# Twenty products of the tile of ones, put on TensorE ahead of its first wait for data

## The chip, the cores and the metric

The kernel runs on one core of a Trainium2 chip. The metric is the device time of one launch in microseconds (us), and lower is better. Three runs of the kernel before took 1052.41, 1053.14 and 1054.65 us; the median is 1053.14 us.

## What is computed

The reference is a small transformer of four layers on 256 latent and 256 context tokens of width 1024, in f32. The first block has two layers with adaptive normalisation: a condition vector passes through a silu and a 1024x3072 matrix for each layer, which gives a shift, a scale and a gate for each feature. The first of these layers mixes with spatial gating and differential attention, the second with latent attention. The second block has two layers with block attention, top-k attention, forgetting attention and a gated merge. For this change only the very start matters:

```python
shift_l, scale_l, gate_l = adaln_terms(c, ada_w[li], ada_b[li])          # silu(c) @ ada_w + ada_b
shift_c, scale_c, gate_c = adaln_terms(c_ctx, ada_w[li], ada_b[li])
xl = rms_norm(h_lat, norm_w[li]) * (1.0 + scale_l[:, None, :]) + shift_l[:, None, :]
xc = rms_norm(h_ctx, norm_w[li]) * (1.0 + scale_c) + shift_c
# then xl @ w_in and xc @ w_in
```

## The kernel before, in words

Everything is written out by hand: each engine has its own list of instructions and waits on semaphores; each engine and each queue works in order.

**Weights.** SyncE (SP) issues all large transfers in one order (L751 to L805): the identity matrix, the four tiles of x and ctx (512 KB each), then four times two "quanta" of the condition weights (L773, two transfers of 512 KB each) and one weight chunk (L762, 512 KB), then the further chunks. A condition quantum has four buffers, a raw chunk has four as well; a transfer waits until its buffer is free (for a raw chunk: until VectorE has split the chunk four before it). ScalarE turns a raw chunk into its upper part `w_hi` (L844), VectorE subtracts to get the rest `w_lo` (L1346), and every projection is three products in the fast f32 format (L2093 to L2095).

**Small vectors.** Nine short transfers on ScalarE's queue (L904) bring the condition vectors, norms and biases as rows of one tile.

**POOL** sets four small constants, the tile for the condition (L815), the 128x128 tile `ones` (L816, semaphore `ones_set`) and two epsilons.

**TensorE's list at the start** (L2237 to L2290). It waits for the identity and the nine vector rows, transposes those rows (L2239), waits for `ones_set`, and for the four tiles of x. Then come, in this order: `turn_x(0)` to `turn_x(2)`, each four transpositions of 128x128 (L2265) into one of two banks, which ScalarE copies out (L865); `condition(0)`, eight products of 128x32 by 128x256 in f32 on the first quantum (L2188; the profile shows sixteen instructions), in two halves of four that each wait for a transfer; `turn_x(3)`; `spread(0, 4)`, four products in f32 that spread the reciprocal roots of the norm over all partitions (L2232; the profile shows eight instructions), which wait for VectorE's column (its last step L1367); `condition_turn(0)`, two transpositions (L2204); `condition(1)`, `turn_x(4)`, `condition_turn(1)`, `turn_x(5)`, `turn_x(6)`, `condition(2)`, `turn_x(7)`; and then the first projection, `value_part("av", ...)`, with the remaining condition quanta between its pieces.

**VectorE** squares the tiles of x, makes the reciprocal roots (L1365 to L1367), finishes each condition quantum (L1487, L1488), forms the scale (L1493), and then makes the scaled tiles of x one by one (L1410), with `w_lo` (L1346) and `h_lo` (L1420) among them. ScalarE makes `h_hi` (L859). The first scaled tile needs the conditions 0 and 1 and the spread roots.

`bank(0)` is the first of three accumulation banks of the projections, free until the first projection writes it with a start flag. `ones` is otherwise read by `sum_squares`, much later.

Of the kernel before, what the change touches and what calls it, by code (L numbers as in the profile page):

```python
# [25 lines left out]
P = 128  # L26
# [143 lines left out]
CB = C0 + C1  # L170
NADA = 3 * KT
ADA_COLS = 256
ADA_FIRST, ADA_ALL, NADA_RAW = 8, 24, 4

ADA_QUANTUM = [4, 0, 5, 1, 6, 2, 7, 3] + list(range(ADA_FIRST, ADA_ALL))
# [4 lines left out]
def ada_pair(j):  # L180

    return ADA_FIRST + 2 * j, ADA_FIRST + 2 * j + 1
# [232 lines left out]
def build_program(nc, t, out):  # L415

    with ExitStack() as ctx:
        def sb(name, shape, dt=F32):
            return ctx.enter_context(nc.sbuf_tensor(name, shape, dt))
# [4 lines left out]
        def sem(name):  # L424
            return ctx.enter_context(nc.semaphore(name))


        with nc.sbuf_tensor("ada_raw", [P, NADA_RAW, KT, ADA_COLS], F32) as ada_raw:
            pass
# [8 lines left out]
        ones = sb("ones", [P, P])  # L438
# [102 lines left out]
        ones_set, eps_set, lam_set = sem("ones_set"), sem("eps_set"), sem("lam_set")  # L541
# [51 lines left out]
        def bank(g):  # L593
            return pj[:, g % NBANK, :]
# [63 lines left out]
        def ada_bank(n):  # L658

            return (sc[:, 1, :], ac[:, :])[n % 2]  # L660
# [88 lines left out]
        def _(sp):  # L749
# [14 lines left out]
            def load_ada(n):  # L764
# [3 lines left out]
                q = ADA_QUANTUM[n]  # L768
                c0 = ADA_COLS * (q % 12)
                src = t["ada_w"][q // 12].rearrange("(k p) m -> p k m", p=P)[:, :, c0:c0 + ADA_COLS]  # L770
                for half in range(2):
# [55 lines left out]
        def _(act):  # L827
# [53 lines left out]
            def ada_evacuate(n):  # L881

                act.wait_ge(ada_summed, n + 1)
                if n >= 2:
                    act.wait_ge(ada_turned, n - 1)
                nc.scalar.activation(ada_rows[:, n % 2, :], ada_bank(n)[:, 0:ADA_COLS], ACT.Copy).then_inc(ada_copied, 1)

# [281 lines left out]
            for lay in range(LAYERS_2):  # L1169
# [40 lines left out]
                def h_turned(use):  # L1210
                    kind, i = TR2[use]
                    at = TB + lay * NT2 + use
                    src = tr[:, (TB + use) % 2, :]
                    if kind == "misc":
                        turned(at, wf, src[:, 0:2 * N_FEW].rearrange("p (i c) -> p i c", i=2))
                    elif kind == "cf":
                        turned(at, decay_rest[0:N_DECAY, :], src[0:N_DECAY, 0:SEQ])
                    elif kind == "mt":
                        _, tiles, hi, _ = merge_turned(lay, *i)
                        if lay == LAST and i == (1, 1):  # L1220
                            split_hi(pos(B2_IN + 3, LAST))
                        act.wait_ge(tr_done, at + 1)
                        nc.scalar.activation(hi, tiles, ACT.Copy, scale=0.5).then_inc(tr_free, 1)
                    else:
                        if i >= 4:
                            act.wait_ge(pv2_done, lay * NDUO + i // 4)
                        turned(at, soft_t[i % 4], src[:, 0:384])
# [856 lines left out]
        def _(pe):  # L2084
# [92 lines left out]
            def condition(n):  # L2177

                if n >= 2:
                    pe.wait_ge(ada_set, n - 1)  # L2180
                condition_sums(n, ada_bank(n)[:, 0:ADA_COLS]).then_inc(ada_summed, 1)

            def condition_sums(n, sums):

                for half in range(2):
                    pe.wait_ge(ada_in[half][n % NADA_RAW], 16 * (n // NADA_RAW + 1))
                    for c in range(4):
                        last = nc.tensor.matmul(sums[32 * c:32 * c + 32, :], cond32[:, 4 * half + c, :],  # L2188
                                                ada_raw[:, n % NADA_RAW, 4 * half + c, :], start=half == 0, stop=half == 1)
                return last  # L2190

            def condition_pair(j):
# [3 lines left out]
                for e, n in enumerate(ada_pair(j)):  # L2196
                    last = condition_sums(n, bank(g)[:, ADA_COLS * e:ADA_COLS * e + ADA_COLS])
                last.then_inc(proj_done, 1)
# [35 lines left out]
                last.then_inc(rs_set, 1)  # L2234


            pe.wait_ge(ident_in, 16)  # L2237
            pe.wait_ge(vec_in, 16 * 9)
            nc.tensor.transpose(tr[:, 0, 0:V_END], vec_rows[0:V_END, :], const[0:V_END, K_ID:K_ID + V_END]).then_inc(tr_done, 1)  # L2239
            pe.wait_ge(ones_set, 1)  # L2240
            for n in range(4):
                pe.wait_ge(x_in[n], 16)
            def value_part(name, j, e, tiles=range(4)):
# [180 lines left out]
            for n, src in enumerate((rs_t, scr[:, HALVED % 2, :], scr[:, (HALVED + 1) % 2, :])):  # L2424
                for i in range(2):
                    last = nc.tensor.matmul(ctx_sums[:, i:i + 1], src[:, SEQ + P * i:SEQ + P * i + P], ones[:, 0:1],
                                            start=(n == 0 and i == 0), stop=False)
# [46 lines left out]
            for s in range(L1_IN):  # L2474
# [4 lines left out]
                if s < L1_IN:  # L2479
# [8 lines left out]
                    elif s == LAT_SLOT:  # L2488
# [3 lines left out]
                        for i in range(4):  # L2492
                            last = nc.tensor.matmul(kv_sums[:, i:i + 1], scr[:, 0, P * i:P * i + P], ones[:, 0:1], start=(i == 0),
                                                    stop=(i == 3))
# [10 lines left out]
                    elif s == 3:  # L2505
                        project(C0 + s, part=(0.0, 0.75))
                        pe.wait_ge(ctx_col, 1)
                        for i in range(2):
                            last = nc.tensor.matmul(ctx_rows[:, P * i:P * i + P], col[:, 2, 2 + i:3 + i].broadcast_to([P, P]),
                                                    ident, start=True, stop=True)  # L2510
# [251 lines left out]
```

## Time and profile before

| What | us |
|---|---|
| median of three runs | 1053.14 |
| lowest and highest of the three | 1052.41, 1054.65 |
| the profiled execution, its own time | 1054.13 |
| its span, first to last instruction | 1051.9 |
| TensorE busy in it | 1031.1 |

The profile is one execution. PE is TensorE's matmul, PEld its weight load, DVE VectorE, ACT ScalarE, POOL GpSimd, SP SyncE; a "q" behind a name is the queue on which an engine issues. A matmul's duration runs from its start to its modelled end, so that products in a row overlap in the records, and the distance from start to start is shorter than one duration. PEclk is the granted clock of TensorE as a share of 2.4 GHz, as far as records of it exist. "Idle before" with an arrow names what ended the idle time. L12 is line 12 of the kernel before.

### The profile page before, as it was taken

Reading aid. Unit: us, or ns where it says so; the run is one execution under the profiler, and the core shown is the slowest. Engines: PE = TensorE matmul, PEld = TensorE weight load, DVE = VectorE, ACT = ScalarE, POOL = GpSimd, SP = SyncE. Lnnn points to the kernel's source line nnn. Section 1 sums busy time; section 2 is a strip of 40 time slices with the busy share of each in tenths; the row PEclk is TensorE's granted clock in tenths of the full one; section 3 lists DMA queues with packets and bytes.
Section 4 is the critical chain, followed back from the end, with each engine's and each line's share of the span. In section 5 each row is a group of like instructions: output and inputs, shape, how many; then the busy total and the mean of one; then the engine's idle time right before and its main releaser. Section 6 shows DMA issues by size and latency. Waiting matters only on the chain.

```text
span 1051.9 us, 17822 instructions
## 1 busy us (share of the span) xinstructions
PE 1031.1 (98%) x6745; PEld 880.1 (84%) x6745; DVE 734.1 (70%) x1569; ACT 592.4 (56%) x1188; POOL 2.6 (0%) x10
## 2 busy tenths in 40 slices
PE   5999999999999999999999999999999999999997
PEld 3677777788996779999898988889989898888886
DVE  4635477786687767798689775658797788665565
ACT  3534245553364556668667664445578767655444
POOL 0000000000000000000000000000000000000000
PEclk9999999999999999999999999999999999999999
DMA  9898661223342225565455556666465456555662
GB/s 324 268 341 258 187 212 42 79 63 100 85 116 80 72 62 142 145 181 141 134 147 160 152 166 188 194 184 181 138 162 161 129 146 166 156 168 178 185 216 82
DMA packets 203693, 165.39 MB, mean 157 GB/s; under 512 B 7116, under 2 KB 172728, under 8 KB 203608
## 3 DMA queue, kind: packets, MB, share of 16 engines
q1 hardware_dynamic: 203088, 163.28, 53.0%
q8 instruction: 54, 0.88, 0.4%
q0 software_dynamic: 192, 0.66, 0.2%
q10 hardware_dynamic: 328, 0.32, 0.1%
q14 instruction: 31, 0.25, 0.1%
HBM read 163.18 MB, written 1.05 MB: 156 GB/s over the span
## 4 chain that ended last, share of the span: by engine, by line
PE 90%; DVE 6%; ACT 2%; issue 1%; DMA 0%; ACTq 0%; DVEq 0%
PE pj L2093 24%; PE pj L2095 23%; PE pj L2094 23%; DVE w_lo L1346 2%; PE tr L2675 1%; PE pj L2188 1%; PE ac L2455 1%; PE tr L2321 1%; PE ac L2605 1%; PE sc L2441 1%; PE sc L2309 1%; PE ac L2335 1%; ACT w_hi L844 1%; PE sc L2444 1%; PE ac L2608 0%
## 5 line engine op out<-in xcount | busy, mean ns | idle before, releaser
L1346 DVE TENSOR_TENSOR w_lo<-raw,w_hi 128x1024 fp32r<-128x1024 f32 (+2 forms) x258 | 309.4, 1202 | 151.5 <-ACT w_hi L844 150.5
L844 ACT ACTIVATE w_hi<-raw 128x1024 fp32r<-128x1024 f32 (+2 forms) x258 | 267.6, 1040 | 97.0 <-PE pj L2095 89.8
L2093 PE MATMUL pj<-h_hi,w_hi 128*128 128x256 f32 (+1 forms) x960 | 296.8, 309 | 0.5 <-DVE m_lo L1752 0.2
L2095 PE MATMUL pj<-h_hi,w_lo 128*128 128x256 f32 (+1 forms) x960 | 290.5, 303 | 0.0
L2094 PE MATMUL pj<-h_lo,w_hi 128*128 128x256 f32 (+1 forms) x960 | 290.3, 302 | 0.0
L2093 PEld LDWEIGHTS pj<-h_hi,w_hi 128*128 128x128 f32 x960 | 183.2, 191 | 15.3 <-issue 7.4
L2095 PEld LDWEIGHTS pj<-h_hi,w_lo 128*128 128x128 f32 x960 | 183.1, 191 | 7.2
L2094 PEld LDWEIGHTS pj<-h_lo,w_hi 128*128 128x128 f32 x960 | 183.3, 191 | 6.4
L2093 PE MATMUL pj<-w_hi,h_hi 128*128 128x512 f32 x344 | 137.5, 400 | 0.5 <-DVE h_lo L1420 0.5
L2095 PE MATMUL pj<-w_hi,h_lo 128*128 128x512 f32 x344 | 134.2, 390 | 0.0
L2094 PE MATMUL pj<-w_lo,h_hi 128*128 128x512 f32 x344 | 134.2, 390 | 0.0
L2093 PEld LDWEIGHTS pj<-w_hi,h_hi 128*128 128x128 f32 x344 | 64.6, 188 | 17.3 <-issue 4.9
L2095 PEld LDWEIGHTS pj<-w_hi,h_lo 128*128 128x128 f32 x344 | 64.6, 188 | 13.9
L2094 PEld LDWEIGHTS pj<-w_lo,h_hi 128*128 128x128 f32 x344 | 64.7, 188 | 12.1
L2093 PE MATMUL pj<-m_hi,w_hi 128*128 128x256 f32 (+1 forms) x160 | 51.5, 322 | 1.1 <-DVE work L1766 0.8
L2095 PE MATMUL pj<-m_hi,w_lo 128*128 128x256 f32 (+1 forms) x160 | 50.4, 315 | 0.0
L2094 PE MATMUL pj<-m_lo,w_hi 128*128 128x256 f32 (+1 forms) x160 | 50.4, 315 | 0.0
L865 ACT ACTIVATE prob_t<-tr 128x512 f32<-128x512 f32 (+2 forms) x56 | 26.2, 518 | 41.9 <-PE tr L2321 40.3
L2093 PE MATMUL pj<-w_hi,m_hi 128*128 128x512 f32 x104 | 40.8, 392 | 0.0
L2095 PE MATMUL pj<-w_hi,m_lo 128*128 128x512 f32 x104 | 40.5, 390 | 0.0
L2094 PE MATMUL pj<-w_lo,m_hi 128*128 128x512 f32 x104 | 40.5, 389 | 0.0
L2093 PEld LDWEIGHTS pj<-m_hi,w_hi 128*128 128x128 f32 x160 | 30.4, 190 | 4.9 <-DVE work L1766 1.7
(386 smaller groups left out, 1487.4 us busy)
## 6 DMA issues: line engine op xcount, KB each, us to landing
raw<-in_w_in_dram SPq DMA_DIRECT2D x152, 512.0 KB, 3.8
ada_raw<-in_ada_w_dram SPq DMA_DIRECT2D x48, 512.0 KB, 8.4
raw<-in_even_w_in_dram SPq DMA_DIRECT2D x28, 512.0 KB, 6.6
raw<-in_w_branch_dram SPq DMA_DIRECT2D x24, 512.0 KB, 3.5
raw<-in_w_out_dram SPq DMA_DIRECT2D x16, 512.0 KB, 4.4
raw<-in_odd_w_in_dram SPq DMA_DIRECT2D x11, 512.0 KB, 3.9
raw<-in_even_w_out_dram SPq DMA_DIRECT2D x8, 512.0 KB, 3.9
raw<-in_odd_w_out_dram SPq DMA_DIRECT2D x8, 512.0 KB, 3.9
```

Of the source, the lines that this page charges most:

```text
L844: last = nc.scalar.activation(hi, src, ACT.Copy)
L865: nc.scalar.activation(dst, src, ACT.Copy).then_inc(tr_free, 1)
L1346: last = nc.vector.tensor_tensor(lo, src, hi.bitcast(F32), ALU.subtract)
L2093: nc.tensor.matmul(dst, lh, rh, start=first, stop=False)
L2094: nc.tensor.matmul(dst, lh, rl, start=False, stop=False)
L2095: return nc.tensor.matmul(dst, ll, rh, start=False, stop=final)
L2188: last = nc.tensor.matmul(sums[32 * c:32 * c + 32, :], cond32[:, 4 * half + c, :], ada_raw[:, n % NADA_RAW, 4 * half + c, :], start=half = ...
L2309: nc.tensor.matmul(sc[:, a, unit_cols(u)], q_e[rows, h, P * i:P * i + P], k_e[rows, h, keys], start=True, stop=True).then_inc(sc_done, 1)
L2321: last = nc.tensor.transpose(tr[:, use % 2, P * j:P * j + P], src[:, P * j:P * j + P], ident)
L2335: last = nc.tensor.matmul(ac[:, P * i:P * i + P], prob_t[:, u % 2, P * j:P * j + P], v_e[:, n, P * h:P * h + P], start=(j == 0), stop=(j = ...
L2441: nc.tensor.matmul(sc[:, e, :], qn_o[:, 2 * hp + e, q], kn_o[:, 2 * hp + e, :], start=True, stop=False)
L2444: last = nc.tensor.matmul(sc[:, e, :], qr_o[rows, hp, q], kr_o[rows, :], start=False, stop=True)
```

## The change

The wait for `ones_set` goes from behind the first transposition to the head of TensorE's list. Behind it come twenty products of the tile of ones with itself (128x128 by 128x128 in f32, one call of `matmul` each), which write the first 128 columns of `bank(0)`; nobody reads the result. The rest of the list follows unchanged.

```diff
--- before.py
+++ after.py
@@ -170,6 +170,8 @@
 CB = C0 + C1
 NADA = 3 * KT
 ADA_COLS = 256
+
+N_WARM = 20
 ADA_FIRST, ADA_ALL, NADA_RAW = 8, 24, 4
 
 ADA_QUANTUM = [4, 0, 5, 1, 6, 2, 7, 3] + list(range(ADA_FIRST, ADA_ALL))
@@ -2234,10 +2236,12 @@
                 last.then_inc(rs_set, 1)
 
 
+            pe.wait_ge(ones_set, 1)
+            for _ in range(N_WARM):
+                nc.tensor.matmul(bank(0)[:, 0:P], ones[:], ones[:], start=True, stop=True)
             pe.wait_ge(ident_in, 16)
             pe.wait_ge(vec_in, 16 * 9)
             nc.tensor.transpose(tr[:, 0, 0:V_END], vec_rows[0:V_END, :], const[0:V_END, K_ID:K_ID + V_END]).then_inc(tr_done, 1)
-            pe.wait_ge(ones_set, 1)
             for n in range(4):
                 pe.wait_ge(x_in[n], 16)
             def value_part(name, j, e, tiles=range(4)):
```

## Rows read from the trace of the kernel before

**Rows 1.** The page: TensorE's share, the queue that fetches code, the chain by engine.
```profile
PE 1031.1 (98%) x6745; PEld 880.1 (84%) x6745; DVE 734.1 (70%) x1569; ACT 592.4 (56%) x1188; POOL 2.6 (0%) x10
...
q8 instruction: 54, 0.88, 0.4%
...
PE 90%; DVE 6%; ACT 2%; issue 1%; DMA 0%; ACTq 0%; DVEq 0%
```

**Rows 2.** Timeline of the start: start us, us, what [idle before it, releaser].
```profile
0.98 0.20 POOL L816 MEMSET ones<- 128x128 f32 x1
...
9.53 0.41 PE L2239 MATMUL tr<-const,scr 108*128 108x108 f32 x1 [9.53 <-DMA scr<-in_c_kv_norm_w_dram]
```

**Rows 3.** Single durations by line, ns min/median/max, in stretches before and after 15.5 us.
```profile
L2265 PE MATMUL tr<-const,work x12: 421/421/474, 9.9 to 12.4; 128*128 128x128 f32 x12
...
L2265 PE MATMUL tr<-const,work x12: 272/273/329, 17.7 to 19.5; 128*128 128x128 f32 x12
...
L2232 PEld LDWEIGHTS sc<-const,col x8: 189/190/311, 15.3 to 16.2; 128*128 128x128 f32 x8
L2232 PE MATMUL sc<-const,col x8: 275/275/292, 15.5 to 16.3; 128*128 128x128 f32 x8
```

**Rows 4.** Timeline of TensorE, 14 to 18 us.
```profile
14.61 1.09 PE L2265 MATMUL tr<-const,work 128*128 128x128 f32 x4
15.52 1.07 PE L2232 MATMUL sc<-const,col 128*128 128x128 f32 x8
...
16.74 1.07 PE L2188 MATMUL ac<-ada_raw,cond 128*32 128x256 f32 x16
17.74 0.66 PE L2265 MATMUL tr<-const,work 128*128 128x128 f32 x4
```

**Rows 5.** Three transfers by line: ns to issue, issue time, us from issue to landing.
```profile
L773 SPq DMA_DIRECT2D ada_raw<-in_ada_w_dram x1: 769/769/769, 3.7 to 3.7; - x1
...
DMA to landing us min/median/max: 9.0/9.0/9.0
...
L773 SPq DMA_DIRECT2D ada_raw<-in_ada_w_dram x1: 572/572/572, 5.8 to 5.8; - x1
...
DMA to landing us min/median/max: 9.9/9.9/9.9
...
L762 SPq DMA_DIRECT2D raw<-in_even_w_in_dram x1: 1974/1974/1974, 15.2 to 15.2; - x1
...
DMA to landing us min/median/max: 9.3/9.3/9.3
```

**Rows 6.** The chain that ended last, 12 to 20 us: start us, us, what.
```profile
12.81 1.87 PE sc L2188 x16
...
17.81 0.59 PE tr L2265 x4
...
19.46 0.87 DVE ntmp L1410 x2
```

**Rows 7.** Timeline of VectorE, ScalarE and SyncE's queue, 13 to 46 us.
```profile
13.48 0.16 DVE L1367 SCALAR_TENSOR_TENSOR col<-col 128x4 f32<-128x4 f32 x1
...
26.18 1.05 ACT L844 ACTIVATE w_hi<-raw 128x1024 fp32r<-128x1024 f32 x1
...
44.05 1.23 DVE L1346 TENSOR_TENSOR w_lo<-raw,w_hi 128x1024 fp32r<-128x1024 f32 x1 [2.02 <-ACT w_hi L844]
...
45.30 0.37 SPq L762 DMA_DIRECT2D raw<-in_even_w_in_dram  x1
```

**Rows 8.** Windows: us, busy us (count) of PE, PEld, DVE, ACT, POOL, PEclk, DMA, GB/s.
```profile
22.00:45.30 23.30, 22.52 (x159) 15.16 (x158) 14.43 (x39) 10.17 (x20) 0.00 (x0) 1.00 1.03 316
```

**Rows 9.** Windows of the end, TensorE alone: us, busy us (count), PEclk, DMA, GB/s.
```profile
1040.00:1045.20 5.20, 5.20 (x24) 1.00 0.00 0
1045.40:1049.70 4.30, 0.00 (x0) 1.00 0.34 127
1049.80:1051.90 2.10, 0.00 (x0) 0.50 0.60 227
```

## The prediction

> **What bounds the kernel now.** I read the page first: TensorE is busy for 98% of the span and carries 90% of the chain that ended last [rows 1]. So time taken off TensorE counts, but only if nothing later gives it back. The added products lie in the first microseconds, so the question is what happens before about 50 us. The timeline of the start shows that the tile of ones is set at 0.98 + 0.20 = 1.2 us, and that TensorE's first instruction starts at 9.53 us, after the last row of the vectors has landed [rows 2]. TensorE has nothing to do for these 8.3 us.
>
> The single instructions then tell of the clock. The clock column of the windows says 1.00 for the middle of the run, but in the first microseconds no rate fits that: a 128x128 transposition takes 421 ns between 9.9 and 12.4 us and 273 ns after 17.7 us [rows 3]; four take 1.09 us at 14.61 and 0.66 us at 17.74 [rows 4]. The change falls into the spreading products: the first takes 292 ns and the others 275, the first weight load 311 ns and most others 190 [rows 3]. So the granted clock was at its lower level (1.2 GHz) from the first instruction to about 15.5 us, and at the upper one (2.4 GHz) from there: it rose 6.0 us after TensorE began to work almost without a pause. That low stretch is what the change can shorten.
>
> **The change, part by part.** *The wait for the ones* moves to the head of TensorE's queue. It is met at 1.2 us, long before anything behind it could run at 9.53 us [rows 2]; where it stood it was long met. Cost: nothing. No DMA is issued or moved; no queue of SP, ACT or POOL is touched.
>
> *Twenty products.* One call is not one instruction here: the spreading is four calls and the profile counts eight matmuls, a condition sum is eight calls and sixteen matmuls, while twelve transpositions are twelve [rows 3, 4]. A true f32 product is two matmuls, so the change adds 40 matmuls and 40 weight loads. Nearest row: the spreading products, same shape and type, eight in 1.07 us at the high clock: (1.07 - 0.275)/7 = 0.114 us from one matmul to the next [rows 3, 4], and twice that, 0.227 us, at the low clock. If the clock rises 6.0 us after the start, as in the trace, that is at 7.2 us: 26 matmuls are done by then, 14 are left at 0.114 us, 1.6 us, and with a tail of 0.2 the last ends at **9.0 us**. Bounds: all at the high clock 40 x 0.114 = 4.6 us, end at 5.8 us; all at the low clock 40 x 0.227 = 9.1 us, end at 10.5 us with its tail. I take 9.0, because the row gives the rise as well as the rate; 9.5 us is only passed if the clock rises after 8.5 us. So the products lie in TensorE's idle 8.3 us and cost nothing; with that cover gone they cost 1.0 us (a rival below). Code: 80 of some 13,500 instructions more, 0.6% of the 0.88 MB that the instruction queue fetches [rows 1]; counted as nothing, hidden by the same idle time.
>
> They write a corner of the first projection bank, whose next writer is TensorE itself, with a start flag. Nobody waits for that.
>
> *What a high clock at 9.53 us is worth.* Halving the low stretch gives 6.0/2 = 3.0 us. But two landings stand in it. The second half of the first condition sum needs a transfer issued at 3.7 us that took 9.0 us: 12.7 us [rows 5]. In the chain that sum ended at 12.81 + 1.87 = 14.68 us [rows 6]; at the high clock its second half takes some 0.6 us (a whole sum takes 1.07 us there [rows 4]), so it ends at 13.3. The spreading needs the column of reciprocal roots, which VectorE has at 13.48 + 0.16 = 13.6 us whatever TensorE does [rows 7]; after one turn of x (0.66) it runs at 14.0 to 15.0 us. The second condition sum needs the transfer issued at 5.8 us, landing 9.9 us later at 15.7 us [rows 5]: it ends at 16.3 instead of 17.81 us [rows 6]. **1.5 us** are left, and what follows, to the first scaled tile at 19.46 us [rows 6], was at the high clock before, so 1.5 us pass on.
>
> *Whether they last.* From 22 to 45.3 us the DMA engines are full (share 1.03) [rows 8], so landings there do not move. The nearest to bind is the second weight chunk: issued at 15.2, landed 9.3 us later at 24.5 us, used by ScalarE at 26.18 us [rows 5, 7]: 1.7 us of slack for 1.5 us of shift. It fits, barely. At 45.30 us the next weight transfer is issued just as VectorE ends its split (44.05 + 1.23 = 45.28 us) [rows 7]; from here transfers follow the computation and move with it. So the 1.5 us reach the end.
>
> *Whether the clock holds through the pause.* From 9.0 to 9.5 us TensorE has nothing to do. The trace has one fall: the last product is at 1045.2 us, the clock is 1.00 until 1049.7 and 0.50 after [rows 9], some 4.6 us later. A pause of 0.5 us is far shorter, and even one from 5.8 us (3.7 us) is.
> The Trainium skill, "TensorE: Matmul & The Clock Gate", section "HAM oscillation — how this bites in real kernels", says that a wait for data inside TensorE's work can send the clock back down, which speaks against a warm-up ahead of a wait; by that rule the gain would be nil if the products ended early enough.
>
> **The sum.** The profiled execution took 1054.13 us around a span of 1051.9 us; it lies 0.99 us above the median of the runs, 1053.14 us (1052.41 to 1054.65). For it the sum gives 1054.13 - 1.5 = 1052.6 us, and against the median 1053.14 - 1.5 = 1051.6 us. Part of the 0.99 us may be a clock that rose later there than in a median run, in which case the median has less to win: I take 1.3 us, **1051.8 us**. A measurement can tell about 0.2%, 2.1 us, from no change, so the forecast is a gain too small to be sure of.
> The same page, section "What's actually happening", says that what watches TensorE's activity does not start with the kernel, so that the moment of the rise differs between executions; the runs shown differ by 2.2 us, and by that rule the profiled 6.0 us are one draw.
>
> **The rivals.**
> - *More than 1.5 us.* The full halving, 3.0 us, if the landings of [rows 5] do not bind as I read them or later waits shorten too: 1050.1 us. Against: those transfers are issued before TensorE does anything, and the engines are full.
> - *Nothing.* The gain is taken back before 45.3 us by a landing (the slack of 1.7 us is thin), or the clock falls in the pause and the low stretch stands as before: 1053.1 us. For: full DMA engines. Against: the late uses of landed data.
> - *Slower.* The products outlast the wait: the clock does not rise on them (all operands are ones), all 40 run at the low clock, the first transposition starts at 10.5 instead of 9.5 us, and the low stretch lasts 6.0 us from there. It decides from a rise later than 8.5 us, or from 8.3/40 = 0.21 us for each matmul on average, which 0.227 is above. Everything shifts by 1.0 us: 1054.1 us. If besides nothing overlapped (0.311 + 0.42 = 0.73 us each at the low clock), it would be over 20 us. Against: the rows' rise after 6.0 us of work, and weight loads beside matmuls in each group.
>
> **How the numbers follow.** Forecast: 0.68. More than 1.5 us: 0.10. Nothing: 0.14. Slower: 0.08. Below 1051.03 us (faster by over 0.2%) lie most of the second case, 0.09, and, with a scatter of 0.8 us for a median, 0.12 of the first: 0.21. Above 1055.25 us lies only the case without overlap and some scatter: 0.03. Within 0.2%: 0.76. The range is the forecast with its scatter, from the edge of the larger gain to the case of nothing: 1050.5 to 1053.4 us.
>
> **What would show it.** In the changed kernel: 40 matmuls from 1.2 us, 0.22 us from one to the next at first and 0.11 at the end, over by 9.0 us; the first transposition of the vectors still at 9.5 us; those between 9.9 and 12.4 us at 273 instead of 421 ns; the first condition sum ending near 13.3 and the second near 16.3 us, the first scaled tile near 18.0 us, and the weight transfer of 45.30 us near 43.8. Still 421 ns there would mean that the clock fell or never rose. Products after 9.5 us mean the slow case; a first scaled tile at 18 us with an unchanged transfer at 45.3 us would say that the DMA engines take the gain back.

## The result and the profile after

The changed kernel took 1054.67 us (median of 21 runs, 1053.50 to 1056.77) beside 1053.14 us for the kernel before in as many runs: a ratio of 1.0019, 95% interval 1.0013 to 1.0025. A gain of 1.3 us was forecast, a loss of about 1.5 us came, and the time lies above the range. A second comparison of the same kernel gave 1.0018 (1.0008 to 1.0028). The ratio itself is within the 0.2% that the prediction set as the bound of "no change", but 21 runs on each side tell it from 1. The ratios compare all runs of both kernels and lie near the quotients of the mean times (here 1055.13 and 1053.18 us), not of the medians: by the means the loss is 1.95 us.

From here on "before" is the kernel before, "after" the changed one; lines of after have numbers larger by 2 to 4. The profiled execution of after took 1054.58 us around a span of 1052.8, against 1051.9 before: 0.9 us more. Its page, with TensorE's busy time and the chain, answers to [rows 1]:

```profile
PE 1036.8 (98%) x6785; PEld 885.5 (84%) x6785; DVE 734.1 (70%) x1569; ACT 592.4 (56%) x1188; POOL 2.6 (0%) x10
...
q8 instruction: 54, 0.88, 0.3%
...
PE 88%; DVE 6%; DMA 2%; ACT 2%; issue 1%; SPq 1%; ACTq 0%; DVEq 0%
```

Nothing in the page explains a loss: the added 5.7 us of TensorE's busy time are about what the products take (6.29 us in the timeline below), the code queue still moved 54 packets, and new are only the 2% of the chain that now hang on a DMA (0% before) and the 1% on SP's queue.

The timeline of after (start us, us, what, [idle before it, releaser]), first to 19 us, answers to [rows 2, 4, 6]:

```profile
1.24 6.29 PE L2241 MATMUL pj<-ones 128*128 128x128 f32 x40 [1.24 <-POOL ones L818]
8.85 0.28 PE L2244 MATMUL tr<-const,scr 108*128 108x108 f32 x1 [1.32 <-DMA scr<-in_c_kv_norm_w_dram]
...
17.66 0.87 DVE L1412 SCALAR_TENSOR_TENSOR ntmp<-x_t,amod,sc 128x256 f32<-128x256 f32 x2
```

Up to here the forecast holds. The 40 products end at 7.5 us, ahead of the vectors (here 8.85 us). They stand 0.22 us apart until 4.5 us and 0.11 us from there, so the clock rose at 4.5 and not 7.2 us. The transpositions run at 273 ns from the first on. The first scaled tile is at 17.66 us, where [rows 6] has 19.46: 1.8 us gained. The 0.3 us above the forecast are not the clock's: the second half of the first condition sum starts at 12.36 us, as its transfer lands, where the forecast took 12.7 us from the trace before. In this execution the data came that much earlier. Then, in the same timeline:

```profile
18.34 0.64 PE L2190 MATMUL sc<-ada_raw,cond 128*32 128x256 f32 x8 [0.40 <-DMA ada_raw<-in_ada_w_dram]
...
20.58 0.64 PE L2190 MATMUL sc<-ada_raw,cond 128*32 128x256 f32 x8 [1.61 <-DMA ada_raw<-in_ada_w_dram]
...
22.10 0.63 PE L2096 MATMUL pj<-w_lo,h_hi 128*128 128x512 f32 x1
22.53 0.63 PE L2097 MATMUL pj<-w_hi,h_lo 128*128 128x512 f32 x1
```

The third condition sum waits for its second half: TensorE is idle from 18.98 to 20.58 us. The chain names the transfer (start us, us, what):

```profile
10.32 10.22 DMA ada_raw<-in_ada_w_dram
20.54 0.04 issue
20.58 0.64 PE sc L2190 x8
```

It was issued at 10.32 us and landed 10.2 us later; before, the same transfer was issued at 10.79 us and landed at 20.1. So most of the 1.8 us go into this landing, which even came 0.4 us later than before: the first product of attention's values starts at 21.56 us, that of before at 22.01, so 0.45 us are left. Right behind, at 21.6 us, the clock falls, as the windows show (us, TensorE busy (count), granted clock, DMA share, GB/s):

```profile
18.20:21.60 3.40, 1.66 (x21) 1.00 1.09 345
21.70:25.00 3.30, 3.30 (x13) 0.50 1.08 363
25.10:45.00 19.90, 19.90 (x147) 1.00 1.01 308
```

Between 18.2 and 21.6 us, ahead of the fall, TensorE is busy for 1.66 us. In the same stretch of before it was busy for 2.72 us, and no fall came:

```profile
18.20:21.60 3.40, 2.72 (x29) 1.00 1.10 348
```

During the 3.4 us at the lower clock the products of attention's values run 0.43 us apart instead of 0.23. At 25 us after is 0.1 us behind before, and at 50 us 0.15: the whole gain is gone. The weight transfer of 45.30 us is issued at 45.44, where 43.8 was forecast; the prediction had named an early first scaled tile with this transfer unmoved as the sign that the gain is taken back.

The rest of the loss comes at 66 us. The last quarter of the pair of condition products waits for its transfer:

```profile
64.32 1.50 PE L2190 MATMUL pj<-ada_raw,cond 128*32 128x256 f32 x24
66.34 0.64 PE L2190 MATMUL pj<-ada_raw,cond 128*32 128x256 f32 x8 [0.53 <-DMA ada_raw<-in_ada_w_dram]
```

In before the same four quarters follow each other without a wait, as one group, and 0.43 us apart:

```profile
64.16 1.93 PE L2188 MATMUL pj<-ada_raw,cond 128*32 128x256 f32 x32
```

The landing came at 66.3 us in after and at 64.8 in before. From there after stays 0.85 to 0.9 us behind to its end: its last product starts at 1045.78 us, that of before at 1044.93. What lies between the two landings is a packet of the queue that fetches TensorE's code. In 57 to 62 us the DMA view of after has one, and that of before has none there (its next is at 64.9 us, behind the landings):

```profile
q1 hardware_dynamic: 1577, 1.77, 106.7%
q8 instruction: 1, 0.02, 1.4%
```

```profile
q1 hardware_dynamic: 1653, 1.77, 108.8%
```

The first two lines are of after, the third is all that before has. 1.4% of 16 engines' time in 5 us is 1.1 us on one DMA engine, for 16 KB, in a stretch in which all engines are full. The transfers beside it show the price. The transfer for which the pair's last quarter waits takes 8.7 or 8.8 us from issue to landing in the six profiles of this document without a fetch between 58 and 62 us, and 9.6 to 10.3 us in the eight with one (8.7 in before, 10.1 in after). After has its fetches at 17.8, 37.3 and 59.0 us where before has them at 28.5, 43.6 and 64.9: as I read it, 80 more instructions ahead of everything bring each block's end, and so the next fetch, to an earlier place in the work (a run with 256 more, below, bears this out). Twice the new place is in front of a landing for which TensorE waits: at 59.0 us (the pair) and at 17.8 us (second half of the third sum). The latter shows in the transfer's own time, over the profiles below. In after, its repeat and the kernel with a fill below, with fetches at 17.8, 17.9 and 17.6 us, it is 10.2, 10.4 and 10.5 us, and TensorE waits 1.6 and 1.8 us in the first two (the fill covers the third). In the eleven other profiles it is 9.3 or 9.4 us, and the wait 0.8 us at most. With the fetch at 18.8 us (20 thin calls) it is 9.3 us, and the next transfer, issued at 11.7 us, takes the 10.3. The same transfer in the kernel "2 wide at x" below:

```profile
L775 SPq DMA_DIRECT2D ada_raw<-in_ada_w_dram x1: 1417/1417/1417, 10.6 to 10.6; - x1
...
DMA to landing us min/median/max: 9.3/9.3/9.3
```

There the wait is half as long and the clock does not fall in the profile.

The Trainium skill, "Runtime: NRT & Kernel Launch", section "Instruction fetch mechanics", says that code comes in blocks of 16 KiB (256 instructions) over a DMA queue of the engine's own, and that this is mostly hidden. The packets here agree with the size (0.88 MB in 54), with 256 instructions more there is one packet more (55), and no wait of TensorE for code shows in the stretches read here; the price that does show is that of the data transfers beside the packets.

### The profile page after: what moved, and what is told of

Same layout as the page of the kernel before. It is cut to its first block, busy times and chain, and to the rows that moved or that the text cites. A ratio compares the mean times of both kernels' runs of the same rounds, so it can differ in the third digit from the quotient of the medians.

```text
span 1052.8 us, 17902 instructions
## 1 busy us (share of the span) xinstructions
PE 1036.8 (98%) x6785; PEld 885.5 (84%) x6785; DVE 734.1 (70%) x1569; ACT 592.4 (56%) x1188; POOL 2.6 (0%) x10
## 4 chain that ended last, share of the span: by engine, by line
PE 88%; DVE 6%; DMA 2%; ACT 2%; issue 1%; SPq 1%; ACTq 0%; DVEq 0%
PE pj L2095 23%; PE pj L2097 22%; PE pj L2096 22%; DMA ada_raw<-in_ada_w_dram 2%; DVE w_lo L1348 2%; PE tr L2679 1%; PE ac L2459 1%; PE pj L2190 1%; PE tr L2325 1%; PE ac L2609 1%; PE sc L2445 1%; PE sc L2313 1%; PE ac L2339 1%; ACT w_hi L846 1%; PE sc L2448 1%
## 5 line engine op out<-in xcount | busy, mean ns | idle before, releaser
L2095 PEld LDWEIGHTS pj<-w_hi,h_hi 128*128 128x128 f32 x344 | 64.9, 189 | 17.2 <-issue 4.9
L2097 PEld LDWEIGHTS pj<-w_hi,h_lo 128*128 128x128 f32 x344 | 64.9, 189 | 14.0
```

The lines of the kernel that those rows point to most:

```text
L2095: nc.tensor.matmul(dst, lh, rh, start=first, stop=False)
L2097: return nc.tensor.matmul(dst, ll, rh, start=False, stop=final)
```

## The experiments

All ran on the chip beside the kernel before. None leaves out part of the computation, since nobody reads what the added products write. "Call" is one call of matmul on the tile of ones, which makes two matmuls and two weight loads, four instructions. The theory after reading the two traces: the loss has two parts, the clock's fall at 21.6 us and the pair's late landing through the code fetch at 59 us. (That the fetch at 17.8 us stands behind the fall too was read only when all profiles were there.) The rivals: scatter; the number of instructions as such; the moved wait; some cost of TensorE's work on ones.

**The changed kernel again**, unchanged.

> The changed kernel again, for a second profile. Theory D (a landing): the waits for condition transfers near 18 to 20.5 us and near 65 us are there again, with a code fetch of the instruction queue shortly ahead of each (17.7 and 58.9 us in the first profile); time 1 to 2 us above the kernel before. Theory C (clock alone): a second low stretch of 3.4 us after 20 us is there again and explains the whole loss; the step of 0.7 us near 65 us is chance and is missing here.

Measured: 1055.36 against 1053.81 us, 1.0018 (1.0008 to 1.0028); fetches at 17.9, 37.6 and 59.2 us; the clock low from 21.83 to 25.24; the pair's last quarter late again (66.34 us). The loss and both of its places repeat. Scatter is out. How often the clock falls can be read from the mean granted clock of each run: it is 0.998 or 0.999 in the profiles without a fall and 0.997 or less in those with one (14 of 14). It is 0.997 or less in 19 of the 21 runs of the result and in 9 of the 12 here, and in 12 of the 104 runs of the kernel before beside the experiments. So the fall belongs to the changed kernel and not to one execution; where in a run it lies the mean does not tell.

**The same 80 instructions with next to no work.**

```diff
-matmul(bank(0)[:, 0:P], ones[:], ones[:], ...)
+matmul(bank(0)[0:32, 0:1], ones[:, 0:32], ones[:, 0:1], ...)
```

> The same twenty calls with one moving column and 32 stationary ones: the same number of instructions, hardly any work, so the clock should be low at 9.5 us as in the kernel before. Theory D (the 80 instructions move TensorE's code fetches into the full DMA engines): fetches again near 18 and 59 us, the late landing near 65 us is there, 0.7 to 1.5 us slower than the kernel before. Theory C (the loss comes from the clock that falls after a raised start): within 0.3 us of the kernel before.

Measured: 1054.16 us, 1.0008 (0.9999 to 1.0016). The 40 matmuls end at 3.5 us and do not raise the clock, which rises at 14.5; there is no fall in the profile. The pair's wait is there all the same (start us, us, what):

```profile
1.25 2.29 PE L2241 MATMUL pj<-ones 128*32 128x1 f32 x40 [1.25 <-POOL ones L818]
...
63.33 1.50 PE L2190 MATMUL pj<-ada_raw,cond 128*32 128x256 f32 x24
65.37 0.64 PE L2190 MATMUL pj<-ada_raw,cond 128*32 128x256 f32 x8 [0.54 <-DMA ada_raw<-in_ada_w_dram]
```

The fetches are at 18.8, 36.6 and 58.0 us. The pair begins 1.0 us earlier than in after (63.33 against 64.32) and loses 0.7 us at its last quarter. So the pair's wait comes from the instructions and not from the clock. What after has on top, 0.1% by the ratios and 1.0 us at the pair's start by the profiles, is what real products add here: the longer wait at 19 us and the fall behind it.

**A quarter of the instructions, about the same time on TensorE.**

```diff
-N_WARM = 20
+N_WARM = 5
...
-matmul(bank(0)[:, 0:P], ones[:], ones[:], ...)
+matmul(bank(0), ones[:], ones[:, 0:1].broadcast_to([P, 4 * P]), ...)
```

> Five calls with 512 moving columns instead of twenty with 128: about the same time on TensorE (20 instructions, 10 matmuls), a quarter of the code. Theory D: the fetches go back to near the places they have in the kernel before (28 and 65 us), the late landings go, the time is 0.5 to 1.5 us below the changed kernel, at or under the kernel before. Theory C: the clock rises early as in the changed kernel, falls again while TensorE waits near 20 us, and the time is that of the changed kernel.

Measured: 1053.80 against 1053.81 us, 0.9998 (0.9989 to 1.0007). The fetches are at 22.9 (not near 28, as expected), 39.0 and 64.3 us, none in 57 to 62, and the pair has no wait:

```profile
1.24 6.03 PE L2241 MATMUL pj<-ones 128*128 128x512 f32 x10 [1.24 <-POOL ones L818]
...
63.91 1.93 PE L2190 MATMUL pj<-ada_raw,cond 128*32 128x256 f32 x32
```

The products run to 7.3 us and raise the clock at 4.2, as in after; the clock falls at 11.04 us, though, in the first stretch of real work, and comes back at 14.46:

```profile
9.00:11.00 2.00, 1.35 (x9) 1.00 1.09 371
11.10:14.40 3.30, 3.20 (x22) 0.50 1.10 349
14.50:45.00 30.50, 28.83 (x221) 1.00 1.04 327
```

As much warm-up with 60 instructions fewer costs 0.2% less than after. It gains nothing, either, over all its runs. The six of its eleven runs with a mean clock of 0.997 took 1053.8 to 1054.95 us, the five others 1052.6 to 1053.5, median 1052.7, where the 29 such runs of before have 1053.5. That is a hint that the early clock is worth some 0.8 us in runs in which it does not fall; five runs don't show it.

**The wait alone**, with no product (N_WARM = 0).

> No products, only the moved wait. Both theories: within 0.3 us of the kernel before. A difference beyond that would mean that the place of the wait counts.

Measured: 1053.70 us, 1.0001 (0.9993 to 1.0010). Fetches 27.6, 41.2, 64.1; no wait at the pair. The moved wait costs nothing, as predicted. Here the clock rose by itself at 13.8 us, and the pair began at 63.25 us, within 0.1 us of the earliest start in any warm kernel (63.14).

**The 80 thin instructions late**, behind the pair and its landings.

```diff
+if s == 8:
+    for _ in range(20):
+        nc.tensor.matmul(sc[0:32, 0, 0:1], ones[:, 0:32], ones[:, 0:1], ...)
```

> The kernel before with the twenty thin calls (80 instructions, hardly any work) at the start of slot 8, behind the first pair of condition sums in the projections. Theory D (it counts where the added code moves TensorE's fetches): fetches stay near 28 and 64 us, the last quarter of the pair near 64.5 to 65.5 us starts 0.4 us after the third and not 1 us after it; time within 0.4 us of the kernel before plus the 0.9 us or so that the calls themselves may cost. Rival (80 instructions cost the same wherever they stand): the time of thin20 and the late quarter.

Measured: 1055.29 against 1053.65 us, 1.0018 (1.0009 to 1.0027). The fetches stay at 28.2, 43.2 and 64.6 us and the pair has no wait. But the calls now stand on TensorE's path:

```profile
78.23 1.39 PE L2353 MATMUL sc<-ones 128*32 128x1 f32 x39
```

They take 1.4 us there, most of the loss of 1.9 us, which is above the 1.3 us that the expectation allowed for. Six of the eleven runs have a mean clock of 0.997; the median of the five others is 1.3 us above such runs of before. So this run says that the early 80 instructions cost by their place, since here they leave the pair alone; it does not say that 80 instructions elsewhere are free.

**Products in the wait at 19 us**, to hold the clock: after, with one wide call before and two between the halves of the third sum.

```diff
+def fill(count):
+    for _ in range(count):
+        matmul(bank(0), ones[:], ones[:, 0:1].broadcast_to([P, 4 * P]), ...)
...
+if n == 2:
+    fill(1 + half)
```

> The changed kernel with one wide product before the first half of condition sum 2 and two before its second half, so that TensorE is not idle while it waits for the landings near 18 and 20.5 us. If the fall of the clock at 21.6 us comes from that idle time and costs 1.2 us (the changed kernel against thin20): no low stretch after 20 us, first projection products at 0.22 us, not 0.43 us, from one to the next, 1 to 1.7 us below the changed kernel; the late landing near 65 us stays. Rival (the fall comes whatever TensorE does, or costs nothing): the time of the changed kernel.

Measured: 1055.27 us, 1.0017 (1.0008 to 1.0026). The 1 to 1.7 us that the expectation had for it did not come. The fall at 21.6 us is gone and the kernel is 1.0 us ahead of before at 50 us. At the pair, which begins at 63.14 us, three of four quarters then wait, the last until 66.96 us, and the clock falls behind them, at 68.0; in this execution, the slowest of its eleven (1058.31 us, median 1055.27), once more at 433 us. The windows:

```profile
25.00:63.00 38.00, 37.56 (x212) 1.00 0.93 281
63.00:68.00 5.00, 3.09 (x35) 1.00 1.07 368
68.10:71.40 3.30, 3.30 (x9) 0.50 1.10 349
```

So the fill cures the fall that it was made for, and the time got is given to the pair's landings, which in this execution bring a fall of their own. Why the pair's last landing was as late as 66.9 us stays open: one weight transfer ahead of it, issued at 51.9 us, took 9.0 us, where the same transfer, issued at the same time in "8 at x" below, took 5.8, and the fetch at 58.6 us comes after it should have landed.

**Ten wide calls, without and with that fill.** The aim was to keep TensorE busy to the first transposition.

> Ten calls of 512 columns: 40 instructions, TensorE's work lasting to 7 or 8 us as in the changed kernel. The pause before 9 us is short, so the clock should hold (in wide5 it fell at 11.0 us). Fetches between those of wide5 (22.9) and of the changed kernel (17.8), so near 20 us, and 61 to 64 near the pair. If the late landing near 65 us is gone: 0.5 to 1.5 us below the changed kernel. The clock may fall again near 21 us, which costs up to 1.2 us.

> Both: ten wide calls, and the three wide calls inside condition sum 2. 52 instructions. If the two causes are all there is: no low stretch after 5 to 8 us, no late landing, 1 to 2 us below the changed kernel's loss, that is 0.3 to 1.3 us below the kernel before. If the DMA engines take the early start back whatever the clock does: the time of the kernel before.

Measured: both missed what was hoped for, 1.0018 (1.0009 to 1.0027) and, in 5 runs, 1.0033 (1.0020 to 1.0045). The sizing was my mistake: a matmul of 512 columns takes 0.85 us at the lower clock and 0.43 at the upper one, so the twenty of them outlast the wait for the vectors by 2.4 us:

```profile
1.24 10.87 PE L2241 MATMUL pj<-ones 128*128 128x512 f32 x20 [1.24 <-POOL ones L818]
11.94 0.26 PE L2244 MATMUL tr<-const,scr 108*128 108x108 f32 x1
```

No fall comes near 21 us. This is the prediction's slower rival, reached by too much work rather than by a late clock. Of the 2.4 us of delay only 0.2 us are left at the pair's start against before (64.32 and 64.16 us), and 1.1 us against the kernel that only waits. The pair waits in both (fetches at 60.4 and 61.8 us), 0.6 us in the first; so the 0.18% is not the delay alone.

**Products against a later mark.** The calls wait for the first tile of x and then run: two wide calls (8 instructions), or eight of the change's own (32).

```diff
+pe.wait_ge(x_in[0], 16)
...
```

> Two wide calls (8 instructions, four matmuls of 0.85 us at the low clock) behind a wait for the first tile of x (landed at 5.2 to 5.6 us), so that the warm-up ends where the data arrives, near 9.0 us, and hardly moves the code. Theory D with the clock: no pause, the clock rises 2 to 4 us earlier than in the kernel before and does not fall near 11 or 21 us, fetches stay near 28 and 64 us, no late landing: 0.5 to 1.2 us below the kernel before. If an early clock never pays, because landings set the pace: within 0.3 us of the kernel before.

> The same TensorE time as x0_two with eight calls of 128 columns, 32 instructions. Theory D: the same clock as x0_two, but the fetch near 64 us moves to 61 to 63 us, and if it comes ahead of the pair's last landing the step of 0.5 to 0.8 us near 65 us is there: 0 to 0.8 us above x0_two. Theory C: the time of x0_two.

Measured: 1.0002 (0.9993 to 1.0011) and 1.0007 (0.9998 to 1.0017). With two wide calls the clock rises at 11.2 us and does not fall in the profile (five of the eleven runs have a mean clock of 0.997; they took 1054.1 to 1054.5 us, the others, but for one, 1052.6 to 1053.1). At 25 to 30 us TensorE is 1.6 us ahead of before. Then half of that is lost. Rows of this kernel, then of before, for ScalarE's split of the second weight chunk and the condition sums of the fifth and sixth quantum (for before's split see [rows 7], 26.18 us):

```profile
25.48 1.06 ACT L846 ACTIVATE w_hi<-raw 128x1024 fp32r<-128x1024 f32 x1 [0.78 <-DMA raw<-in_even_w_in_dram]
...
28.74 1.07 PE L2190 MATMUL sc<-ada_raw,cond 128*32 128x256 f32 x16
...
32.41 1.07 PE L2190 MATMUL ac<-ada_raw,cond 128*32 128x256 f32 x16
```

```profile
30.32 1.07 PE L2188 MATMUL sc<-ada_raw,cond 128*32 128x256 f32 x16
...
33.15 1.07 PE L2188 MATMUL ac<-ada_raw,cond 128*32 128x256 f32 x16
```

TensorE is 1.58 us ahead at 28.7 us and 0.74 at 32.4. The transfer of the sixth quantum is not what it waits for (landed by 31.5 us); it waits 0.3 us for VectorE's `h_lo` and 0.3 us for ScalarE's `tanh`, and the chain leads from there back to the second weight chunk, issued at 15.0 us and landed 10.5 us later. ScalarE waits 0.78 us for it and is only 0.70 us ahead of before with its split. This is the landing that the prediction had named, at 9.3 us of flight. It takes 9.3 us in the six profiles without a fetch between 17.5 and 22.9 us and 10.2 to 10.8 us in the eight with one. And the pair starts 37.9 to 38.0 us after this split in all 14 profiles: what the start of a kernel has won by then is what reaches the pair.

The pair starts at 63.41 us, no earlier than in the kernel that only waits. With eight calls the clock rises at 8.3 us, the split waits for the chunk as well (25.19 us), and the pair starts at 63.14 and waits again for its last quarter, 0.5 us (fetch at 60.2 us).

**Ten thin calls** (40 instructions).

> Ten thin calls, 40 instructions, hardly any work: the dose between the kernel before and thin20. Theory D: it is not a price for each instruction but a question of the place: the second fetch near 60 to 61 us as in wide10, the late landing near 65 us whole (0.5 to 0.8 us), the time that of thin20. A price for each instruction would give half of thin20's difference and half of the step.

Measured: 1.0010 (1.0002 to 1.0019). Fetch at 59.5 us, the pair's last quarter at 65.23 instead of 64.5 us: the wait is as long as with 80 instructions and not half, so it is not a price for each instruction. The clock rose at 12.3 us, and in this execution there is a fall of the clock from 428.7 to 432.1 us.

**Sixty-four thin calls** (256 instructions, one block of code more).

> 64 calls of one column instead of 20 wide ones: 128 matmuls and 128 weight loads, 256 instructions, which is one whole block of the instruction queue more. At 0.057 us from one matmul to the next, as in the 20 thin calls, they end at about 8.6 us, still ahead of the vectors. Theory (what costs at the pair is where in time a block of TensorE's code is fetched, not how many instructions were added): all later blocks are cut at the same places of the work as in the kernel before, so they are fetched near 28, 43 and 64 us again, none lies between 57 and 62 us, the pair's four quarters run 0.43 us apart without a wait, its first quarter starts at 63.2 to 64.2 us, and the ratio is 0.999 to 1.0005. Rival (each added instruction costs, whatever its place: 80 of them cost some 0.08 to 0.1%): 256 cost about 0.3%, ratio 1.002 to 1.003, and the pair's last quarter waits as with 80.

Measured: 1053.96 against 1053.41 us, 1.0007 (0.9998 to 1.0016). The profile does what the first theory says. Fetches lie in 24 to 25, 42 to 44 and 64 to 65 us, near those of before; none in 57 to 62, and the pair runs without a wait. The block that is more is fetched at 8 to 10 us:

```profile
1.24 6.99 PE L2241 MATMUL pj<-ones 128*32 128x1 f32 x128 [1.24 <-POOL ones L818]
...
63.42 1.93 PE L2190 MATMUL pj<-ada_raw,cond 128*32 128x256 f32 x32
```

Three times the change's instructions, and its wait at the pair is gone: it is the place of a fetch that decides and not the number. By the count of instructions 1.002 to 1.003 was due, and the interval ends below. The ratio missed the theory's range too (up to 1.0005): at 11 runs these ratios can't place 0.05%, and this run does not differ from the 20 thin calls in time, only in the wait. Its extra fetch has a price of its own early on: the third sum's second half starts at 20.62 us, 0.6 later than with the wait alone.

**Side by side.** The pair's wait is how much later than 0.43 us the last quarter starts behind the third.

| kernel | added instructions | fetch near 60 us | pair's first quarter, wait | clock low again | ratio |
|---|---|---|---|---|---|
| before | 0 | 64.9 | 64.16, none | no | 1 |
| wait alone | 0 | 64.1 | 63.25, none | no | 1.0001 |
| 2 wide at x | 8 | 63.8 | 63.41, none | no | 1.0002 |
| 5 wide | 20 | 64.3 | 63.91, none | 11.0 to 14.5 | 0.9998 |
| 64 thin | 256 | 64 to 65 | 63.42, none | no | 1.0007 |
| 8 at x | 32 | 60.2 | 63.14, 0.5 | no | 1.0007 |
| 10 thin | 40 | 59.5 | 63.22, 0.7 | at 428.7 | 1.0010 |
| 20 thin | 80 | 58.0 | 63.33, 0.7 | no | 1.0008 |
| after | 80 | 59.0 | 64.32, 0.7 | 21.6 to 25.0 | 1.0019 |

In all 14 profiles, those of the other five kernels among them, the pair waits if a fetch lies between 58 and 62 us (8 of 8), and does not if it comes at 63.8 us or later (6 of 6). The column on the clock is that of the one profiled execution.

To see the pair's wait without the falls, the runs with a mean clock of 0.998 or more can be compared alone, by their medians. Without a fetch near 60 us: wait alone 0.2 us above before (11 runs), 64 thin 0.4 above (9), 2 wide at x 0.4 below (6), 5 wide 0.8 below (5). With one: 8 at x 0.5 above (8), 20 thin 0.6 (9), 10 thin 0.9 (7). That agrees with the 0.5 to 0.7 us of the profiles; with so few runs it is no more than that.

## Why the prediction was wrong

*Right.* The products lie in TensorE's idle time, 40 of them at 0.22 and then 0.11 us, and end before the data (7.5 us; 9.0 forecast, since the clock rose after 3.3 us of work and not after 6.0). The moved wait costs nothing. The clock rises early and holds through the pause. The first two condition sums end at 13.0 and 15.9 us (13.3 and 16.3), and the first scaled tile is 1.8 us earlier (1.5), 0.3 us of it because the data came earlier in this execution.

*"Code: 80 of some 13,500 instructions more, ... counted as nothing".* This step failed. I had costed the fetching of 80 instructions and asked whether TensorE would wait for them. It doesn't. What the 80 instructions do is to move the later fetches in time, the first by 10.7 us, and one of 1.1 us fell in front of the pair's last landing: 0.7 us in the profile, and 0.08% in the kernel that has only this part (20 thin calls). That kernel's interval reaches to 0.9999, so the size of this part rests on the profiles.

*"Whether they last": the landings.* I took one landing, the weight chunk used at 26.18 us with 1.7 us of slack, for the nearest to bind. A nearer one was in the same trace: the second half of the third condition sum, landing at 20.1 us. The list should have held every transfer that was issued before 15 us and not only the weights'. At that landing, 20.5 us in after, the 1.8 us shrink to 0.45 on TensorE, but it does not spend them by itself: with the fill, whose third sum ends later still, 1.0 us is there at 50 us. It takes the fall behind it to lose the rest. The chunk that I had named does bind, with its slack gone: in the four kernels whose fetch comes at 22.3 to 22.9 us (2 wide and 8 at x, 5 wide, 10 thin) it flies 10.2 to 10.8 us instead of 9.3, and ScalarE waits 0.5 to 0.8 us for it. In after it does not bind (landed at 24.9 us, used at 26.31). So the rival "nothing", which I gave 0.14, comes nearest: a landing and a fall took the gain, though neither the landing nor the pause that I had in mind, and a loss came on top.

*The clock holds.* I asked it of one pause, that ahead of the first transposition. The fall came with the wait that the gain itself had uncovered, at 20.58 us: TensorE arrives early, waits 1.6 us, and the clock falls for 3.4 us. The price is about 1.0 us (the pair's start against the 20 thin calls; 1.0019 against 1.0008); against the kernel with the fill it is 1.2 us. The rule that the prediction weighed and set aside, from the Trainium skill, "TensorE: Matmul & The Clock Gate", section "HAM oscillation — how this bites in real kernels", holds here one wait further on than where I looked. The fill between the halves, which took this fall away, supports the wait as its cause. And the wait was as long as 1.6 us because of the fetch at 17.8 us: two other kernels as early at this point (2 wide and 8 at x, third sum at 18.55 us) wait 0.8 us there and keep the clock in their profiles. So the code probably stands behind both parts of the loss; for the fall that is a comparison of profiles, and no kernel moved that fetch alone.

*The size of the gain.* The 1.5 us were measured against one execution, whose clock rose at 15.5 us. It rose at 12.3, 13.8, 14.4, 14.5 and 15.0 us in other kernels without real products at the start. With a rise at 13.8 us the pair starts at 63.25 us, and with one at 11.2 or 8.3 us at 63.41 and 63.14: in these profiles a rise ahead of about 14 us gave nothing that lasted. ScalarE's split of the second chunk, 38 us ahead of the pair, came at 25.2 to 25.5 us with a rise at 8.3, 11.2, 12.3, 13.8, 14.4 and 14.5 us alike, and in the first three it waited for the chunk's landing, late behind a fetch. What an early clock is worth with no fetch in the chunk's flight was not tried: landing after 9.3 us, at 24.3, and the pair 38.0 us behind it would be some 0.9 us ahead of the kernel that only waits, an estimate from these rows. None of the versions tried beats the kernel before.

*The slower rival* was a single mechanism, products that outlast the wait. It was not this one. Where it did come, in the ten wide calls, it did not pass on whole as the prediction had it ("Everything shifts"): of 2.4 us, 0.2 us reached the pair against before and 1.1 us against the kernel that only waits.

What is open: 0.7 us at the pair and 1.0 us for the fall make 1.7 us, near the 1.5 to 2.0 measured, but each part is known to some 0.5 us at best, since a ratio of 11 runs has an interval of 1 us on either side. In the profile the two parts show as one late start and one late landing, and the last offset is only 0.9 us, because the profiled execution of before had a late rise: against the kernel that only waits it is 1.65 us (last product at 1045.78 and 1044.13 us), 1.07 at the pair's start and 0.6 behind it.

## What to carry to other kernels

Warming the clock in an idle stretch is worth only what the next landings let through: list every landing up to the end of the full DMA stretch, with its slack, before counting the microseconds. An engine that arrives early at a landing waits there, and the clock can fall behind that wait (1.6 us of wait, 3.4 us at the lower clock, about 1.0 us lost here). Instructions added to a long unrolled program shift the later code fetches, so compare where the fetches lie before a difference of 0.1% is put down to the edit; few wide instructions move the fetches less than many narrow ones (5 wide calls 0.9998, 20 narrow ones 1.0019), if they are sized to end with the wait (10 wide calls did not, 1.0018).

## What the hardware showed besides

- A fetch of 16 KB of code takes about 1.1 us on one DMA engine when all are full, and the transfers in flight behind it take 0.9 to 1.6 us longer (at the pair 9.6 to 10.3 us instead of 8.7; the second weight chunk 10.2 to 10.8 instead of 9.3).
- Pauses of TensorE behind the warm-up: after paused for 1.3 us (7.5 to 8.85 us) and its repeat for 1.5, and both kept the clock there; with five wide calls it paused for 1.8 us (7.3 to 9.1) and the clock fell at 11.04 us. In the wait at 19 us, 0.8 us went without a fall, and 1.6 and 1.8 us came ahead of one. These are single executions and set no limit.
- Falls also come in dense work, in some executions only. With ten thin calls TensorE was busy for 7.45 of 7.7 us ahead of one (us, TensorE busy (count), granted clock, DMA share, GB/s):

```profile
421.00:428.70 7.70, 7.45 (x65) 1.00 0.76 205
428.80:432.10 3.30, 3.30 (x17) 0.50 0.03 8
```

Nothing in these traces says why. With the fill at 19 us such a fall, at 433.2 us, moved the offset to before from 3.1 to 4.6 us. Within one kernel the runs with a mean clock of 0.997 or less have, by their medians, times some 1 to 2 us above the others (before 1.3 to 1.9 in four sets of runs, 10 thin 1.2, 2 wide at x 1.3, 5 wide 1.7, the calls behind the pair 0.9); after itself shows 0.5, with only two runs without a fall to compare. Among the 35 runs of the kernel before beside the first four experiments, the six with a mean granted clock of 0.997 took 1054.4 to 1055.7 us and the others 1052.6 to 1054.4: much of the scatter of this kernel is the clock.
